# Output-projection and expert loads in halves, a norm-gain wait later, and two reorderings in the recurrent mixers

**Profile.** One profiled execution on the slowest core, in us unless ns is written; L12 is line 12 of the kernel. 1 busy time (PEld: TensorE's weight loads), 2 busy tenths in 40 slices (PEclk: granted clock), 3 DMA queues, 4 the chain that ended last, 5 costly groups with the idle time before them and its releaser, 6 DMA issues.

```text
span 2529.2 us, 43330 instructions
## 1 busy us (share of the span) xinstructions
PE 2065.5 (82%) x18678; PEld 1491.8 (59%) x18678; DVE 872.0 (34%) x1342; ACT 428.7 (17%) x838; POOL 153.6 (6%) x143
## 2 busy tenths in 40 slices
PE   6999998899799999988889888776666666666665
PEld 4999856667676888777789887322322222222222
DVE  5565651157236437300164334222222222222222
ACT  2100111150112110011134333110101010111101
POOL 0000000000000010100035410000000000000000
PEclk9999988799997999989999998888888888788887
DMA  5555432124322345513357374999999999999996
GB/s 158 147 167 168 125 114 61 56 84 126 94 76 85 109 139 152 147 53 90 93 159 221 129 266 166 420 422 422 422 422 422 422 422 422 422 422 422 422 422 283
DMA packets 355452, 592.82 MB, mean 234 GB/s; under 512 B 16944, under 2 KB 302000, under 8 KB 304864
## 3 DMA queue, kind: packets, MB, share of 16 engines
q1 hardware_dynamic: 332432, 566.16, 60.3%
q10 hardware_dynamic: 21616, 21.29, 2.5%
q0 software_dynamic: 1280, 3.54, 0.6%
HBM read 587.10 MB, written 3.87 MB: 234 GB/s over the span
## 4 chain that ended last, share of the span: by engine, by line
PE 52%; DMA 33%; DVE 6%; DVEq 3%; issue 2%; ACT 2%; SPq 1%; ACTq 1%; POOL 0%; POOLq 0%
PE bank L1868 25%; DMA arena<-in_e_up 19%; DMA arena<-in_e_down 10%; PE bank L1893 9%; PE bank L1566 3%; PE bank L998 3%; PE bank L1589 2%; DVE arena L586 1%; DMA arena<-in_w_out 1%; PE bank L886 1%; DVE arena L583 1%; DVEq L584 1%; SPq L1490 1%; DVEq L631 1%; DVE arena L580 1%
## 5 line engine op out<-in xcount | busy, mean ns | idle before, releaser
L1868 PE MATMUL bank<-arena 128*128 128x256 f32 (+3 forms) x2944 | 694.7, 397 | 0.1
L1868 PEld LDWEIGHTS bank<-arena 128*128 128x128 f32 (+2 forms) x2944 | 564.7, 194 | 125.2 <-issue 28.1
L1566 PE MATMUL bank<-arena 128*32 128x256 f32 x4096 | 307.5, 466 | 166.4 <-DMA arena<-in_e_up 166.4
L1566 PEld LDWEIGHTS bank<-arena 128*32 128x32 f32 x4096 | 159.9, 133 | 336.0 <-DMA arena<-in_e_up 153.5
L1766 DVE TENSOR_TENSOR arena<-arena,bank 128x512 f32<-128x512 f32 x264 | 169.5, 684 | 517.0 <-PE bank L1543 504.0
L1589 PE MATMUL bank<-arena 128*32 128x512 f32 x1024 | 168.0, 815 | 106.0 <-DMA arena<-in_e_down 105.6
L1989 ACT ACTIVATE arena<-bank 128x256 f32<-128x256 f32 (+5 forms) x211 | 81.7, 388 | 922.7 <-PE bank L1868 664.8
L1893 PE MATMUL bank<-tokens_upper,weights_upper 128*128 128x272 f32 (+3 forms) x624 | 181.5, 291 | 5.5 <-DVEq L2097 5.1
L1893 PE MATMUL bank<-tokens_lower,weights_upper 128*128 128x272 f32 (+3 forms) x624 | 181.0, 290 | 0.0
L1893 PE MATMUL bank<-tokens_upper,weights_lower 128*128 128x272 f32 (+3 forms) x624 | 180.7, 290 | 0.0
L1589 PEld LDWEIGHTS bank<-arena 128*32 128x32 f32 x1024 | 44.2, 142 | 206.3 <-issue 174.8
(11 more groups left out here) (350 smaller groups left out, 1709.1 us busy)
## 6 DMA issues: line engine op xcount, KB each, us to landing
arena<-in_e_gate SPq DMA_DIRECT2D x64, 2048.0 KB, 29.2
arena<-in_e_up SPq DMA_DIRECT2D x64, 2048.0 KB, 32.9
arena<-in_e_down SPq DMA_DIRECT2D x64, 2048.0 KB, 31.0
arena<-in_w_in SPq DMA_DIRECT2D x116, 1024.0 KB, 5.2
arena<-in_w_branch SPq DMA_DIRECT2D x24, 1024.0 KB, 5.3
arena<-in_w_out ACTq DMA_DIRECT2D x16, 1024.0 KB, 7.7
arena<-in_w_q_up SPq DMA_DIRECT2D x8, 576.0 KB, 3.9
arena<-in_w_kv_up SPq DMA_DIRECT2D x4, 1024.0 KB, 4.9
```

The costliest lines, as they stand in the source:

```text
L1566: mm = pe.matmul(psum[2][32 * q:32 * q + 32, 0:256], XGT[:, b, jj, 32 * m:32 * m + 32], w[:, :, k, 128 * q:128 * q + 128], start=h == 0 an ...
L1868: mm = pe.matmul(psum[m % 2][0:rows, 0:cols], lhs, rhs, start=first, stop=last)
```

**Timings so far.**

| what | us |
|---|---|
| median of 3 runs | 2533.39 (2526.87 to 2534.68) |
| the profiled execution | 2531.07, span 2529.2 |
| TensorE matmul busy | 2065.5 (82%) |
| VectorE / ScalarE busy | 872.0 (34%) / 428.7 (17%) |
| chain that ended last | PE 52%, DMA 33%, DVE 6% of the span |
| 600 to 800 us | PE busy 180.09, DMA share 0.31, clock 0.92 |
| 1100 to 1200 us | PE busy 85.45, DMA share 0.22, clock 0.95 |
| 1450 to 1500 us | PE busy 43.68, DMA share 0.61, clock 0.93 |
| 1700 to 2450 us | PE busy 504.98 of 750, DMA share 1.01, 422 GB/s |

**Reference program.**

```python
proj = rmsnorm(x) @ w_in                       # D = 2048; split into the inputs of all mixers and gates
y_a = gated_deltanet(...)                      # 8 heads of 128, chunked, "GDN"
y_b = mla(...)                                 # latent attention, 8 heads
y_c = rwkv7_time_mix(...)                      # 16 heads of 64, state S carried through time
merged = sum(sigmoid(gate_i) * (y_i @ w_branch[i]) for i in range(3))
h = x + merged @ w_out                         # 2048 x 2048
# 32 experts; top group of 4, then top 2 of its 8
out = h + sum(p_e * ((silu(t @ w_gate[e]) * (t @ w_up[e])) @ w_down[e]) for the chosen e)
```

**Change tried.**

1. GDN: one more RKV block (7 instead of 6) runs before the chunk chain, one fewer after it.
2. RWKV: the turned values go to PSUM bank 3 instead of bank 5 (bank 5 also takes state increments that VectorE reads), and `tokens(c)` no longer waits for the state update `r_st`. The state products of chunk c (`SG` x `RS`) are put ahead of the wait for the turned tokens `r_tk`, which now stands only before the products on the values.
3. Output projection: the two 1 MB loads of a block are issued apart, each when its own place is free, and between the roundings of the block before; they no longer wait for the sum on VectorE.
4. Output projection: TensorE's wait for the router's loads and the norm's gains (`f_ld`) moves from before block 0 into block 2, before the first logits.
5. Experts: a second semaphore, `e_half`, gates the second issue of each slot. The first two slots are released in halves, at blocks 2 and 3, and 4 and 5, where both halves of a slot were released at 2 and at 4. In the expert loop both semaphores are raised together.

```diff
--- before.py
+++ after.py
@@ -368,7 +368,7 @@
                 pool.dma_start(TT.rearrange("p c q s -> p (c q) s")[32 * h:32 * h + 32],
                              gdn_u.rearrange("(h c) (s t) -> h s c t", h=4, s=C)[h]).then_inc(d_ul, 16)
 
-        RKV_EARLY, RKV_PREP = 2, 6
+        RKV_EARLY, RKV_PREP = 2, 7
         RKV_CHAIN = RKV_EARLY + 4 + RKV_PREP
 
         def rkv_block(pe, j):
@@ -877,12 +877,11 @@
 
                 if c:
                     pe.wait_ge(r_tk, c)
-                    pe.wait_ge(r_st, c)
                 t = slice(C * c, C * c + C)
                 for h in range(RH):
                     i, q = h // 2, h // 4
                     for j, src in enumerate((T3[half(h), i, t], XR[half(h), 1, i, t], XR[half(h), 2, i, t])):
-                        b, at = (psum[4], 128 * q + 64 * j) if j < 2 else (psum[5], 64 * q)
+                        b, at = (psum[4], 128 * q + 64 * j) if j < 2 else (psum[3], 64 * q)
                         mm = pe.matmul(b[quad(h), at:at + 64], src, ident[half(h), half(h)], start=True, stop=True,
                                        tile_position=(64 * (h % 2), 32 * (h % 4)))
                 mm.then_inc(r_tok, 1)
@@ -892,7 +891,6 @@
             pe.wait_ge(q_ul, 64)
             for c in range(NC):
                 t = slice(C * c, C * c + C)
-                pe.wait_ge(r_tk, c + 1)
                 if c:
                     pe.wait_ge(r_st, c)
                 for h in range(RH):
@@ -900,6 +898,7 @@
                     if c:
                         pe.matmul(o, SG[half(h), h // 2, t], RS[half(h), h // 2, :], start=h < 4, stop=False,
                                   tile_position=(64 * (h % 2), 32 * (h % 4)), skip_group_check=True)
+                pe.wait_ge(r_tk, c + 1)
                 for h in range(RH):
                     q, o = h // 4, psum[6][quad(h), 64 * (h // 4):64 * (h // 4) + 64]
                     mm = pe.matmul(o, AM4[quad(h), c, q, 96:128], VV[quad(h), c % 2, q, :], start=not c and h < 4, stop=True,
@@ -977,10 +976,11 @@
                                        start=p == 0 and k == 0, stop=p == 7 and k == 1)
                 mm.then_inc(f_lg, 1)
 
-            pe.wait_ge(f_ld, 80)
             for p in range(8):
                 if p in (2, 4):
                     pe.sem_inc(e_used, 1)
+                if p in (3, 5):
+                    pe.sem_inc(e_half, 1)
                 if p == 0:
                     pe.wait_ge(pev, M_OUT)
                 elif p >= 2:
@@ -1003,6 +1003,8 @@
                         mm.then_inc(o_half, 1)
                 if p >= 1:
                     turn_sum(p - 1)
+                if p == 2:
+                    pe.wait_ge(f_ld, 80)
                 if p >= 2:
                     logits(p - 2)
             logits(6)
@@ -1082,15 +1084,17 @@
             evac(act, m, GB[:, u % 2, :], ACT.Sigmoid, cols=SEQ)
             evac(act, m + 1, BB[:, u % 2, :], cols=SEQ)
 
-        def out_load(act, p):
-
-            n = N_OUT + 2 * p
+        def out_load(act, p, half):
+
             if p < 2:
-                act.wait_ge(pdone, max(uses_with(N_LAST + 18 + 2 * p), uses_with(N_LAST + 19 + 2 * p)))
-            for a in range(2):
-                at, landed, _ = raw_place(n + a)
-                act.dma_start(view(at, 8, 256), w_out.rearrange("(k p) n -> p k n", p=128)[:, 8 * a:8 * a + 8, 256 * p:256 * (p + 1)]
-                              ).then_inc(landed, 16)
+                act.wait_ge(pdone, uses_with(N_LAST + 18 + 2 * p + half))
+            elif half == 0:
+                act.wait_ge(o_half, p - 1)
+            else:
+                act.wait_ge(pdone, M_OUT + 2 * (p - 1))
+            at, landed, _ = raw_place(N_OUT + 2 * p + half)
+            act.dma_start(view(at, 8, 256), w_out.rearrange("(k p) n -> p k n", p=128)[:, 8 * half:8 * half + 8, 256 * p:256 * (p + 1)]
+                          ).then_inc(landed, 16)
 
         def out_upper(act, p, half):
 
@@ -1150,7 +1154,7 @@
                     act.wait_ge(r_up, c - 1)
                     act.wait_ge(r_yp, c - 2) if c > 2 else None
                 act.activation(BK[:, c % 2], psum[4][:, :].rearrange("p (q a n) -> p q a n", q=4, a=2), ACT.Copy)
-                act.activation(VV[:, c % 2], psum[5][:, 0:256].rearrange("p (q n) -> p q n", q=4), ACT.Copy)
+                act.activation(VV[:, c % 2], psum[3][:, 0:256].rearrange("p (q n) -> p q n", q=4), ACT.Copy)
                 act.drain().then_inc(r_tk, 1)
 
             keep(0)
@@ -1188,8 +1192,9 @@
                     act.wait_ge(s_ht2, 2)
                     act.dma_start(H2, x.rearrange("(a p) d -> p a d", a=2)).then_inc(xh, 16)
                 if u == 46:
-                    out_load(act, 0)
-                    out_load(act, 1)
+                    for p in range(2):
+                        for z in range(2):
+                            out_load(act, p, z)
                     out_upper(act, 0, 0)
                 if u == 47:
                     act.dma_start(FN, norm_ffn.broadcast_to([128, D])).then_inc(f_ld, 16)
@@ -1201,12 +1206,12 @@
             out_upper(act, 0, 1)
             act.activation(stats[:, 397:398], stats[:, 396:397], ACT.Sqrt)
             for p in range(8):
-                if p < 7:
-                    out_upper(act, p + 1, 0)
-                    out_upper(act, p + 1, 1)
+                for z in range(2):
+                    if p < 7:
+                        out_upper(act, p + 1, z)
+                    if p < 6:
+                        out_load(act, p + 2, z)
                 act.wait_ge(h2s, 2 * p + 2)
-                if p < 6:
-                    out_load(act, p + 2)
                 for a in range(2):
                     act.activation(OSQ[:, a], H2[:, a, 256 * p:256 * (p + 1)], ACT.Square,
                                    accum_out=stats[:, 144 + 8 * a + p:145 + 8 * a + p])
@@ -1454,7 +1459,7 @@
         assert W0 + D + KT * 36 <= A_E + 8192
 
         eld = [sem(f"expert_weights_loaded{i}") for i in range(4)]
-        e_used = sem("expert_slots_free")
+        e_used, e_half = sem("expert_slots_free"), sem("expert_slots_free_for_second_halves")
         f_sq, f_rt, f_hn, f_ld = sem("ffn_squares"), sem("ffn_roots"), sem("ffn_normed"), sem("router_loaded")
         f_pn, f_sr, f_rc = sem("sum_times_norm"), sem("squares_summed"), sem("ffn_reciprocals")
         f_t, f_tc, f_lg = sem("ffn_turned"), sem("ffn_turned_kept"), sem("logits")
@@ -1486,12 +1491,16 @@
                             if part < 2:
                                 dst = ering[:, slot, :].rearrange("p (a m n) -> p a m n", a=2, m=2)
                                 for a, w in enumerate((e_gate, e_up)):
+                                    if a:
+                                        sp.wait_ge(e_half, (r * (NE // 4) + i) * 12 + (c + 1))
                                     src = w[ds(i * 4 + j, 1), 1024 * part:1024 * (part + 1), :].rearrange("e (m p j) n -> p (e m) (j n)", m=2, j=4)
                                     sp.dma_start(dst[:, a], src).then_inc(eld[slot], 16)
                             else:
                                 dst = ering[:, slot, :].rearrange("p (k n) -> p k n", k=4)
                                 src = e_down[ds(i * 4 + j, 1), :, :].rearrange("e (k p) n -> p (e k) n", p=128)
                                 for a in range(2):
+                                    if a:
+                                        sp.wait_ge(e_half, (r * (NE // 4) + i) * 12 + (c + 1))
                                     sp.dma_start(dst[:, 2 * a:2 * a + 2], src[:, 2 * a:2 * a + 2]).then_inc(eld[slot], 16)
 
             one_round(0)
@@ -1506,6 +1515,7 @@
         def pe_moe(pe):
             pe.drain()
             pe.sem_inc(e_used, 2)
+            pe.sem_inc(e_half, 2)
             pe.wait_ge(f_oh, 1)
             pe.matmul(psum[5][:, 0:64], con_("lt"), OS.rearrange("p a n -> p (a n)"), start=True, stop=False)
             pe.matmul(psum[5][:, 32:64], con_("ones"), OS[:, 0], start=False, stop=True).then_inc(f_rk, 1)
```

**Estimate beforehand.** TensorE's order of work and waits sets the pace up to the experts; from about 1566 us the expert loads do. Gains of 7 + 19 + 23 = 49 us gave 2484 us, range 2472 to 2502 us.

**Effect.** Faster: a run takes 1.8% less time than it did.

The changed kernel takes 2485.68 us as the median of 4 runs (2484.68 to 2487.21) against 2531.5 us for the kernel before, measured beside it: a ratio of 0.9821, with a 95% interval of 0.9803 to 0.9839. That is 45.8 us less.

The account below looks back on a forecast made before the run.

Parts of the forecast that it names:

- The norm's wait: Output projection: without the wait for the norm's gains, block 0 starts when its first half is split, 6 us earlier.
- the chunk's term: RWKV, each of 8 chunks: 1.81 us state-update wait goes, 0.65 us state products slide into ScalarE's copy; 8 x 2.4 us.
- The way to end slower: Denser TensorE gets less clock, waits move to split weights, tighter load order adds a stall: 2545 us; chance of slower 0.02.
- GDN, 7 us forecast: One 7.6 us RKV block fits into the idle 9.70 us before the chunks, one fewer runs afterwards; gain 7 us.
- RWKV, 19 us forecast: In 8 chunks the state-update wait goes and state products slide into ScalarE's copy, 2.4 us each; gain 19 us.
- Output projection, 23 us forecast: Block 0 starts 6 us earlier, two weight waits go for 12.5 us, slower blocks recover 5 us; together 23 us.
- The two waits of 6.3 us: Output projection: waits of 6.32 and 6.21 us go with half the expert data ahead and an earlier issue; 12.5 us.
- the clock's return: Output projection: without idle time, blocks of 13.40 and 13.68 us against 11.55 and the first two mostly recover, 5 us.
- The first two blocks: Output projection: they took 24.46 us against 23.1; most of this comes back without idle time, within the 5 us.

**Why the prediction was right, and where its steps missed.**

**The main cause.** The kernel is 45.8 us faster because TensorE stands idle for less time in four places ahead of the experts. The experts' loads run at about 422 GB/s from the release of the last two slots to the end, and this release came 46.5 us earlier (1517.70 against 1564.20 us). The two largest parts are the projection's and experts' loads, whose undoing alone cost 18.0 us (2503.63 us; 16.7 us by the trace), and the RWKV part, whose undoing alone cost 16.3 us (2501.97 us; 16.6 us by the trace at the release). The norm's wait put back alone cost 5.2 us, the GDN block put back alone 4.6 us; these two are inside the spread of the timing and rest on the traces. The four together are 44.1 us by the medians; that this comes so near to 45.8 us is in part luck, as each of them is blurred by a few us.

**The sum.** The forecast was 2484 us, 49 us less in three stages. It came within 2 us of the measured 2485.68 us, in part by luck: the terms below missed by 1 to 3 us each, RWKV's too small and the others too large, and the chunk's term was too large by 3 us, which the clock made up. The way to end slower that the forecast named, a lower clock for a denser TensorE with the waits moved to the split weights, did not come: in the RWKV stage the clock rose from 0.93 to 0.98, and only block 0 still waited for a split.

**What bounds the kernel: right.** The forecast said that TensorE's path moves the end one for one up to the experts. Of 46.5 us ahead at the release, 44.9 were left at the end. The 1.6 us went at the start of the experts: from the issue of the first down weights to the end 965.0 us passed before and 966.6 after. In between TensorE has to free the first expert slot, before the loads of the last two slots run dry, and it did so 19.8 us after that issue before (next gate load at 1583.98 us), 22.2 us after it now (1539.87). The windows of the second gather, first before, then after (length, busy time of PE, PEld, DVE, ACT, POOL, granted clock, DMA share, GB/s), have the same 20 matmuls at a clock of 1.00 and at 0.54:

```profile
1577.20:1579.10 1.90, 1.90 (x20) 0.46 (x20) 0.70 (x3) 0.00 (x0) 0.00 (x0) 1.00 1.01 427
```

```profile
1531.50:1535.00 3.50, 3.47 (x20) 0.65 (x20) 0.22 (x1) 0.00 (x0) 0.00 (x0) 0.54 1.00 421
```

Behind that the DMA row of the changed kernel has two slices of 355 and 311 GB/s among ones of about 420. This explains the 1.6 us in part only: the kernel with late projection loads freed that slot after 20.1 us and took 965.1 us from the release to the end, but the one with the GDN block put back freed it after 22.1 us and took 965.4 us.

**GDN, 7 us forecast, 5.0 to 5.7 found between the traces before and after, 3.8 with the block put back.** The forecast had the extra block of 7.6 us fit into the idle 9.70 us ahead of the chunks, without touching what they wait for. The extra block did fill idle time (5.40 us of it left, from 9.70), and the norm behind the chunks stayed covered. What the step left out is that a block done earlier also releases its slot earlier, so that a weight load starts. That load met the four small reads that the chunks wait for: they landed after 3.8 us instead of 2.3 us, as the kernel with the block put back shows, and the chunks started at 643.79 us instead of 641.80, or 640.48 with the block put back. How much is lost hangs on a few microseconds: in the kernel with the norm's wait put back, which has the same GDN code, the reads were issued from 632.25 to 634.3 us, before the load at 637.01, and landed after 2.7 us, and the chunks started at 639.56 us.

**RWKV, 19 us forecast, 20.1 found in the stage, 16.3 by the undone kernel's time.** The size is right, the make-up isn't. The forecast took 2.4 us off each of 8 chunks: the wait of 1.81 us for the state update, and the state products slid under ScalarE's copy. An undisturbed chunk went from 21.12 us (1190.81 to 1211.93) to 19.13 us (1086.12 to 1105.25), 2.0 us and not 2.4; 8 x 2.0 is 16 us. The full 2.4 us came only in the first chunk, which has no output products before its turns: from the increments to the value products it took 4.72 us (1059.71 to 1064.43), against 7.11 us with the RWKV part undone (1060.54 to 1067.65). Later this stretch took 6.84 us in the undisturbed chunk (1098.41 to 1105.25) and 6.73 us at best, against 8.83 us before (1203.10 to 1211.93). The removed wait itself was not lost: in five chunks the turns start 2.77 us behind the increments instead of 4.65 us, which is the whole 1.81 us. But then what follows, from the turns to the value products, is no shorter than 3.96 us, before 4.18 us; where it takes 3.62 us, the turns start later, 3.22 us behind the increments. Why the two don't come together isn't shown.

The rest of the stage's gain goes along with a higher clock, which was not isolated. It has to make up for more than the missing 4 us, as idle time of TensorE put down to `issue` grew from 4.9 to 10.3 us in the stage (see the last section). The windows from 1035 to 1240 us, first before, then after (length, busy time of PE, PEld, DVE, ACT, POOL, granted clock, DMA share, GB/s), show 0.93 and 0.98; with the RWKV part undone it was 0.93 again:

```profile
1035.00:1240.00 205.00, 171.33 (x3311) 148.81 (x3310) 12.61 (x25) 24.15 (x61) 19.77 (x27) 0.93 0.30 85
```

```profile
1035.00:1240.00 205.00, 186.31 (x3579) 161.52 (x3578) 15.93 (x30) 29.67 (x68) 22.04 (x30) 0.98 0.32 92
```

That the values had to change banks for the wait to go is a matter of who touches a bank: bank 5 also holds the increments that VectorE reads at that time. The Trainium skill, on its page "PSUM — Partial Sum Buffer" (PSUM bank collisions raise a hardware error), says that TensorE writing and VectorE reading the same bank and quadrant at once raises an error. No run here shows it, since no kernel without the wait kept bank 5.

**Output projection, 23 us forecast, 21.4 found (4.5 ahead of block 0, 16.9 behind it).**
- The norm's wait was 6 us in the forecast, and that is its size: before, the lower part of block 0's first half was made at 1434.99 us (first line below), and the block started 6.3 us behind it; with the norm's wait put back into the changed kernel it was 6.5 us, and without it 0.14 us. What the term left out is that this half itself came later. TensorE ran out of other work 1.6 us before the lower part was made in the kernel before (1433.44 us), and 2.6 us before it in the changed kernel (1408.90 against 1411.50): the first load, issued 8.3 us ahead of that point in both, was being rounded 5.6 us after its issue before and 6.7 us after it now. So the wait fell from 7.82 to 2.74 us. Another 0.6 us went in the merge blocks ahead, which makes 4.5 us. Why the load took longer isn't shown.

```profile
1432.70 2.29 DVE L1319 TENSOR_TENSOR parts_at<-arena,parts_at 128x2048 fp32r<-128x2048 f32 x1 [11.56 <-ACT parts_at L1105]
```

- The two waits of 6.3 us went, as forecast, and the blocks behind them went from 13.40 and 13.68 us to 11.55 us: 12.5 + 4.0 = 16.5 us. So the clock's return was worth a quarter of this term.
- The first two blocks did not recover: 24.46 us before, 24.38 after. The forecast had counted about 1.3 us for them. In the changed kernel they came behind 2.74 us of idle time. But in the same code they took 22.86 us behind 2.62 us of idle time (expert slots released whole again) and 24.24 us behind 2.58 us (this and late projection loads), so whether this term comes is chance here, and what decides it stays open.
- The forecast gave the removal to two things at once, less expert data ahead and an earlier issue. The runs show that each is enough, or nearly: with the expert slots released whole again the kernel took 2486.09 us, with late projection loads 2485.39 us, with both 2503.63 us. From the start of block 2 to the release the traces have 81.5, 83.9 and 98.2 us, against 81.5 us in the changed kernel. Before, a pair of loads issued 2 us after 4 MB of an expert landed last, 15.5 us after its issue, and TensorE stood idle for 6.3 us. Behind 2 MB the loads landed about 10 us after their issue, and all but 1.32 and 0.83 us was covered. Issued ahead of the expert's data, its first half isn't behind it at all, and the second half is needed half a block later.

Why a load behind 4 MB lands last can be read in the kernel before, in the DMA view from 1460 to 1480 us (queue: packets, MB, share; then issues: KB each, us to landing). q1 is the experts' queue, q10 that of the projection:

```profile
q1 hardware_dynamic: 544, 4.19, 54.0%
q10 hardware_dynamic: 2326, 2.35, 33.1%
...
arena<-in_e_gate SPq DMA_DIRECT2D x1, 2048.0 KB, 9.1
arena<-in_e_up SPq DMA_DIRECT2D x1, 2048.0 KB, 14.3
arena<-in_w_out ACTq DMA_DIRECT2D x2, 1024.0 KB, 15.5
```

The experts' packets are 7.7 KB each, the projection's 1.0 KB. If the queues had been served byte for byte, the two 1 MB loads would have been done once 4 MB had moved after their issue, ahead of the expert's second 2 MB; they landed after it. From 1466.2 to 1479.0 us the experts' queue moved 4.01 MB in 521 packets, the projection's 1.13 MB in 1117. The Trainium skill, on its page "DMA: Bandwidth & Descriptors" (Queues, rings and completion order), says that each DMA engine goes round between the queues that have work, a packet at a time; by that rule the queue with the larger packets moves more bytes, and this trace agrees in the direction but not one for one, as two small packets went for each large one of the profile. A run with equal packets was not made, so this part of the cause is read, not isolated.

**What to carry to other kernels.**

Where a wait for data is only a few microseconds long, look for all the ways to have the data sooner, and count the gain once: here less traffic ahead of a load and an earlier issue of it were worth 14 and 17 us each, and together no more than 17. When work is moved into idle time, ask what its end releases: the block that filled the idle time in GDN also started a load that delayed the transfers which the idle time was waiting for. An idle wait that is removed can give back less than its length, where what stands behind it is late as well (6.3 us of the norm's wait gave back 4.5 us, as the first half's split came later), and more, where the idle time had lowered TensorE's clock. The second can be read in the rows before, in the blocks behind a wait; the first only where the next thing waited for can be found in them.

**What the runs showed of the hardware that was not expected.**

TensorE has stalls that no semaphore explains, of 1.2 to 3.2 us, in the long runs of small matmuls. They are there in all kernels. In the changed kernel's RWKV stage, TensorE's waits from 1030 to 1245 us begin with the first line below; the second is one of the four:

```profile
PE bank L885 <- issue: 6.6, 4, 2.3
...
1164.80 1.35 PE L885 MATMUL bank<-arena 64*32 64x64 f32 x46 [1.95 <-issue]
```

Before, the same place (the turns) had 1.4 us of them in two, under 14.5 us of waits for the state update. The traces point to a cause. The queue q8, which the profile calls the instructions' queue, moves one packet of 16 KB at each such stall (packets, MB and share of the whole changed kernel):

```profile
q8 instruction: 99, 1.62, 0.3%
```

At the stall shown above this packet runs from 1162.34 to 1163.27 us, and the stall ends 1.5 us behind it. In all eight kernels each stall of over 1.2 us in the small matmuls, from 910 to 945 us and in the RWKV stage, has such a packet, and the packet ends 1.2 to 1.5 us before the stall does. In the kernel before, the same packet of a chunk (1161.63 to 1162.51 us) fell into the wait for the state update, which lasted to 1164.21 us and so hid it. This reads as TensorE waiting for instructions that are still being loaded. It was not isolated, as no kernel with fewer instructions there was run.

After the two 6.3 us waits TensorE's clock is lower for about 4 us and then full. In the kernel with both load measures undone the windows behind the first wait read as follows (the columns are those of the windows above):

```profile
1454.90:1459.00 4.10, 4.07 (x20) 4.10 (x21) 2.93 (x3) 1.72 (x6) 3.26 (x1) 0.52 0.48 141
1459.00:1462.00 3.00, 3.00 (x28) 3.00 (x27) 0.00 (x0) 0.00 (x0) 0.00 (x0) 1.00 1.09 386
```

0.52 is close to the lower of the two levels (1.2 of 2.4 GHz): 20 matmuls in 4.1 us, against 28 in 3.0 us right behind. That is the 1.7 to 2.1 us by which each block after such a wait was longer than 11.55 us.
